# Inverse of the delta rule's triangular matrices: two heads share one stationary matrix, the one as a lower, the other as a transposed upper problem

## The diff under test

Heads h and h + 2 are paired (c = 0, 1). Heads 0 and 1 are handled as before; of heads 2 and 3 the transposed problem is solved, which is upper triangular. Lower and strictly upper triangle share one 128x128 matrix: `pairs[t]` holds `lt` of head c plus L of head c + 2. One tile `both[t]` of eight matrices holds the inverses: its first half `inv[t]` the lower X of heads 0 and 1 and the transposed X of heads 2 and 3, its second half `turned[t]` the lower X of heads 2 and 3 and the transposed X of heads 0 and 1.

- `level_one`: two products a step in place of four; the moving operand `mixed` takes even column blocks from head c and odd column blocks from head c + 2, 128 columns in all. The mask, now symmetric (m or its transpose) for n of 1 and more, keeps for each column block what belongs to it.
- `mix` (new, on ScalarE, for levels 1 to 5): copies `mixed` of `turned[t]`, 256 elements a partition, into the second half of `t1[s % 2]`. It waits for the update of the same chunk one level before, and for `level_two` of two steps before.
- `level_two`: four products of 128 columns a step in levels 1 to 5, in place of eight of 64; in level 6 four of 64 columns as before, with `turned[t]` on one side.
- `level_mask`: 256 elements in place of 512. `level_update`: two operations of 256 elements as before, on the `mixed` pattern; in level 6 two of 128 in place of one of 256.
- `first_inverse`: reads bank "lt" itself, five operations of 256 elements and one of 1024, in place of four of 512; the four copies of `lt` by ScalarE go.
- The copies of "yg" stand after the `mix` of steps 3, 7, 11 and 15. `invT` and `wT` become functions that pick the half of `both`; other buffers in `ring[2]` move.

```diff
+        else:
+            c[:, CN["lvl"] + n * P:CN["lvl"] + (n + 1) * P] = m | m.T
...
-        lt = [by_heads(y[:, t, 0:DW]) for t in range(T)]
+        pairs = [y[:, t, 0:2 * P].rearrange("p (h s) -> p h s", h=2) for t in range(T)]
...
+        both = [ring[2][:, 2 * t * DW:2 * (t + 1) * DW].rearrange("p (s j) -> p s j", j=P) for t in range(T)]
+        inv = [both[t][:, 0:DH, :] for t in range(T)]
+        turned = [both[t][:, DH:2 * DH, :] for t in range(T)]
...
+        def mixed(heads, n, pair=None):
+
+            b = 1 << n
+            ap = heads if pair is None else heads[:, pair, :]
+            blocks = (P if pair is None else P // 2) // b
+            return bass.AP(ap.tensor, ap.offset, [list(heads.ap[0]), [2 * b, blocks], [2 * P + b, 2], [1, b]])
...
-                four(l, "t1", lambda h: lt[t][:, h, :], lambda h: inv[t][:, tok(h)], T * (n - 1) + t)
+                s = T * (n - 1) + t
+                pe.wait_ge(*vacant(l, "t1", s))
+                bank, full = writer(l, "t1", s)
+                for c in range(2):
+                    ins = pe.matmul(bank[:, tok(c)], pairs[t][:, c, :], mixed(inv[t], n, c), start=True, stop=True)
+                ins.then_inc(*full)
...
-                if n > 1:
+                if n < LEVELS - 1:
+                    pe.wait_ge(*after(l, "mixed", s + 1))
+                else:
                     pe.wait_ge(*after(l, "invT", s - T + 1))
...
                 if n < LEVELS - 1:
-                    for h in range(DH):
-                        pe.matmul(bank[:, 64 * h:64 * (h + 1)], by_heads(invT[t])[:, h, :],
-                                  level_cols(t1[s % 2][:, h, :], n, 0), start=True, stop=True)
-                for h in range(DH):
-                    ins = pe.matmul(bank[:, 256 + 64 * h:256 + 64 * (h + 1)], t1[s % 2][:, h, :],
-                                    level_cols(invT[t][:, tok(h)], n, 1), start=True, stop=True)
+                    for c in range(2):
+                        pe.matmul(bank[:, tok(c)], t1[s % 2][:, 2 + c, :], t1[s % 2][:, c, :], start=True, stop=True)
+                    for c in range(2):
+                        ins = pe.matmul(bank[:, tok(2 + c)], t1[s % 2][:, c, :], t1[s % 2][:, 2 + c, :],
+                                        start=True, stop=True)
+                else:
+                    for c in range(2):
+                        pe.matmul(bank[:, tok(c)][:, 64:], turned[t][:, c, :], t1[s % 2][:, c, 64:],
+                                  start=True, stop=True)
+                    for c in range(2):
+                        ins = pe.matmul(bank[:, tok(2 + c)][:, 64:], t1[s % 2][:, c, :], turned[t][:, 2 + c, 64:],
+                                        start=True, stop=True)
...
-                copy_out(l, "lt", lt[0], 0)
-                copy_out(l, "lt", lt[1], 1)
...
+                def mix(s):
+
+                    n, t = 1 + s // T, s % T
+                    if n > 1:
+                        act.wait_ge(*after(l, "invT", s - T + 1))
+                    else:
+                        act.wait_ge(*after(l, "inv0", t + 1))
+                    if s >= 2:
+                        act.wait_ge(*filled(l, "up", s - 2))
+                    act.activation(t1[s % 2][:, 2:4, :].rearrange("p c (k w b) -> p (c k) w b", w=2, b=1 << n),
+                                   mixed(turned[t], n), ACT.Copy).then_inc(*did("mixed"))
...
-                link(tt(by_heads(inv[t]), dn[t % 2], every(lvl[:, 0, :]), ALU.mult))
-                link(tt(by_heads(inv[t]), every(ident), by_heads(inv[t]), ALU.subtract))
-                dve.wait_ge(*emptied(l, "lt", t))
-                link(tt(by_heads(invT[t]), lt[t], every(lvl[:, LEVELS, :]), ALU.mult))
-                tt(by_heads(invT[t]), every(ident), by_heads(invT[t]), ALU.subtract).then_inc(*did("inv0"))
+                dve.wait_ge(*filled(l, "lt", t))
+                bank, free = reader(l, "lt", t)
+                lt, d = by_heads(bank[:, :]), dn[t % 2]
+                tt(pairs[t], lt[:, 0:2, :], d[:, 2:4, :], ALU.add)
+                tt(inv[t][:, 2:4, :], lt[:, 2:4, :], every(lvl[:, LEVELS, :], 2), ALU.mult)
+                tt(turned[t][:, 2:4, :], lt[:, 0:2, :], every(lvl[:, LEVELS, :], 2), ALU.mult).then_inc(*free)
+                tt(inv[t][:, 0:2, :], d[:, 0:2, :], every(lvl[:, 0, :], 2), ALU.mult)
+                link(tt(turned[t][:, 0:2, :], d[:, 2:4, :], every(lvl[:, 0, :], 2), ALU.mult))
+                tt(both[t], every(ident, 8), both[t], ALU.subtract).then_inc(*did("inv0"))
...
-                tt(t1[s % 2], by_heads(bank[:, :]), every(lvl[:, n, :]), ALU.mult).then_inc(*free)
+                tt(t1[s % 2][:, 0:2, :], bank[:, 0:2 * P].rearrange("p (c j) -> p c j", c=2), every(lvl[:, n, :], 2),
+                   ALU.mult).then_inc(*free)
...
+                    part = lambda c: bank[:, 2 * c * P:2 * (c + 1) * P].rearrange(
+                        "p (g w b) -> p g w b", w=2, b=1 << n)
+                    cols = mixed(inv[t], n)
+                    tt(cols, cols, part(0), ALU.subtract).then_inc(*did("inv"))
+                    cols = mixed(turned[t], n)
+                    tt(cols, cols, part(1), ALU.subtract).then_inc(*did("invT"))
```

More of the change, by code:

```diff
@@ L232 @@
     "gg_ln": 1, "e_last": 1, "e_own": 1, "e_start": 1, "conv0": 12, "g_exp": 1, "ss_go": 4, "ss_k": 4, "eg": 4,
-    "decay": 4, "sq": 4, "ss_o": 4, "ln_sq": 4, "pad": 1, "gu": 4, "rs_go": 4, "rs_k": 4, "dn_low": 4, "dt_up": 4,
-    "kdec": 4, "kb": 4, "qt": 4, "y_att": 4, "rs_o": 4, "ln_rs": 4, "g_abs": 1, "silu": 24, "gg_abs": 1,
+    "decay": 4, "sq": 4, "mixed": 20, "ss_o": 4, "ln_sq": 4, "pad": 1, "gu": 4, "rs_go": 4, "rs_k": 4, "dn_low": 4,
+    "dt_up": 4, "kdec": 4, "kb": 4, "qt": 4, "y_att": 4, "rs_o": 4, "ln_rs": 4, "g_abs": 1, "silu": 24, "gg_abs": 1,
     "gcum_in": 1, "x_own": 1, "x_last": 1, "x_cross": 1, "gcol": 1, "kd": 1, "gla_in": 1, "gm": 1, "conv": 12,
-    "gstate": 3, "ny_gla": 4, "d_arg": 4, "masked": 4, "inv0": 4, "inv": 20, "invT": 24, "state": 3, "y_rec": 4,
+    "gstate": 3, "ny_gla": 4, "d_arg": 4, "masked": 4, "inv0": 4, "inv": 24, "invT": 24, "state": 3, "y_rec": 4,
     "ln_mean": 4, "ln_done": 4,
@@ L2076, in block_two @@
         ka2 = ka[:, :, :].rearrange("p a s -> p (a s)").rearrange("p (c t b j) -> p c t b j", c=2, t=T, b=2)
[L2077 to L2080, removed]
+        both = [ring[2][:, 2 * t * DW:2 * (t + 1) * DW].rearrange("p (s j) -> p s j", j=P) for t in range(T)]
+        inv = [both[t][:, 0:DH, :] for t in range(T)]
+        turned = [both[t][:, DH:2 * DH, :] for t in range(T)]
+        squares = [ring[2][:, n * DW:(n + 1) * DW] for n in range(4, 8)]
         attT = [by_heads(gqk[:, t, :]) for t in range(T)]
@@ L2099, in every, with invT, wT @@
             return ap.unsqueeze(1).to_broadcast([P, n, ap.shape[-1]])
-        def level_cols(ap, n, odd):
-            return ap.rearrange("p (g two b) -> p g two b", two=2, b=1 << n)[:, :, odd, :]
+        def invT(t, h):
+            return turned[t][:, 2 + h, :] if h < 2 else inv[t][:, h, :]
+        def wT(t, h):
+            return both[t][:, h if h < 2 else h + 2, :]
+        def mixed(heads, n, pair=None):
[3 more added lines that the diff above has]
+            return bass.AP(ap.tensor, ap.offset, [list(heads.ap[0]), [2 * b, blocks], [2 * P + b, 2], [1, b]])
         def first_weights(sp):
@@ L2287, in turn_w @@
                 pe.wait_ge(*after(l, "kb", t + 1))
-                four(l, "wT", lambda h: kn[:, t, h, :], lambda h: by_heads(invT[t])[:, h, :], t - 1)
+                four(l, "wT", lambda h: kn[:, t, h, :], lambda h: invT(t, h), t - 1)
             def solve(l, t):
@@ L2295, in solve @@
                 for h in range(DH):
-                    ins = pe.matmul(bank[:, tok(h)], by_heads(invT[t])[:, h, :], vb[:, t, h, :],
+                    ins = pe.matmul(bank[:, tok(h)], invT(t, h), vb[:, t, h, :],
                                     start=h == 0, stop=not t and h == DH - 1)
@@ L2301, in solve @@
                     for h in range(DH):
-                        ins = pe.matmul(bank[:, tok(h)], wT[t][:, h, :], st[:, h, :], start=False, stop=h == DH - 1)
+                        ins = pe.matmul(bank[:, tok(h)], wT(t, h), st[:, h, :], start=False, stop=h == DH - 1)
                 ins.then_inc(*full)
@@ L2669, in run_scalar @@
                 z_tanh(l, "N3", 0, 0, NW1, 20)
-                copy_out(l, "lt", lt[2], 2)
                 z_tanh(l, "N3", 1, 0, NW1, 21)
-                copy_out(l, "lt", lt[3], 3)
                 z_tanh(l, "N3", 2, 0, NW1, 22)
                 z_tanh(l, "N3", 3, 0, NW1, 23)
-                for t in range(T):
-                    copy_out(l, "yg", actT[:, DH:KD, tok(t)], t, scale=prm[:, l, PC2["glag"]:PC2["glag"] + 1])
+                def mix(s):
[8 more added lines that the diff above has]
+                                   mixed(turned[t], n), ACT.Copy).then_inc(*did("mixed"))
+                for s in range(T * (LEVELS - 2)):
+                    mix(s)
```

(15 more changed lines are left out.)

## The computation

```python
    kk = jnp.einsum("bhnid,bhnjd->bhnij", k_beta, kc)
    lower = jnp.eye(c, dtype=f32) + jnp.where(strict, kk * decay, 0.0)
    rhs = jnp.concatenate([vc * bc[..., None], k_beta * jnp.exp(G)[..., None]], axis=-1)
    uw = lax.linalg.triangular_solve(lower, rhs, left_side=True, lower=True)
    u, w = uw[..., :dv], uw[..., dv:]
```

## The kernel as it stood

| | |
|---|---|
| time, median of 3 runs (lowest to highest) | 2100.92 us (2100.28 to 2102.86) |
| the profiled execution: its time, its span | 2102.94 us, 2101.1 us |
| mean granted clock of TensorE, as a share of full speed | 0.958 |
| busy share of the span: TensorE, its weight loads | 94%, 57% |
| busy share of the span: VectorE, ScalarE, GpSimd | 38%, 21%, 21% |
| steps of the inverse (first `level_one` to first `solve`), layer 1 | 1554.78 to 1616.51 us |
| the same, layer 2 | 1950.13 to 2011.86 us |

### Profiler output for the unedited kernel

How to read it: one execution, slowest core, us unless ns; L and a number is a source line. 1 busy time by engine, 2 the same in 40 slices (tenths; PEclk the granted TensorE clock), 3 DMA queues, 4 the chain that set the end, 5 groups by cost and what they waited for, 6 DMA issues and landing times.

```text
span 2101.1 us, 25762 instructions
## 1 busy us (share of the span) xinstructions
PE 1967.9 (94%) x10102; PEld 1192.8 (57%) x10102; DVE 802.2 (38%) x1957; ACT 448.8 (21%) x1213; POOL 433.2 (21%) x463
## 2 busy tenths in 40 slices
PE   7999997999996999897989996999999989999997
PEld 4566555555553566555545553546679544556973
DVE  2735345122113734436212123235554323455534
ACT  4333211111112333210111111122310112232011
POOL 0101302433431101311324331001330000024000
PEclk9999897999997999997989998999899999999999
DMA  5121067999933121065999965120020021101100
GB/s 214 35 83 41 0 272 276 422 395 366 375 141 148 54 83 41 1 270 183 415 400 387 393 257 212 40 80 31 31 81 1 32 90 73 48 31 71 41 1 40
DMA packets 52824, 323.39 MB, mean 154 GB/s; under 512 B 20876, under 2 KB 22188, under 8 KB 29920
## 3 DMA queue, kind: packets, MB, share of 16 engines
q1 hardware_dynamic: 33344, 292.28, 35.2%
q0 software_dynamic: 19360, 29.45, 3.9%
HBM read 404.21 MB, written 30.93 MB: 207 GB/s over the span
## 4 chain that ended last, share of the span: by engine, by line
PE 87%; DVE 5%; DMA 4%; ACT 1%; issue 1%; POOL 0%; SPq 0%; POOLq 0%; DVEq 0%; ACTq 0%
PE bank L932 14%; PE bank L562 14%; PE bank L2188 11%; PE bank L2174 8%; PE bank L950 8%; PE bank L574 4%; PE bank L2159 4%; DMA b_nat<-xn_rows,b_rows_ix 3%; PE bank L2349 3%; PE bank L2340 3%; PE bank L548 2%; PE bank L2280 2%; PE bank L914 2%; PE bank L2277 2%; PE bank L2151 1%
## 5 line engine op out<-in xcount | busy, mean ns | idle before, releaser
L932 PE MATMUL bank<-b_arena,b_nat 128*64 128x256 f32 x3008 | 345.8, 383 | 3.7 <-DVE b_nat L1412 3.7
L562 PE MATMUL bank<-b_arena 128*128 128x512 f32 (+2 forms) x768 | 308.6, 556 | 2.6 <-issue 2.2
L932 PEld LDWEIGHTS bank<-b_arena,b_nat 128*64 128x64 f32 x3008 | 219.2, 139 | 154.1 <-issue 61.0
L1412 DVE TENSOR_TENSOR b_nat<-bank,b_prm 128x512 f32<-128x512 f32 x94 | 65.1, 693 | 438.3 <-PE bank L914 330.3
L2188 PE MATMUL bank<-b_actT,b_ring 128*128 128x512 f32 x512 | 224.0, 594 | 0.0
L562 PEld LDWEIGHTS bank<-b_arena 128*128 128x128 f32 x768 | 145.3, 194 | 137.2 <-issue 107.4
L950 PE MATMUL bank<-b_arena,b_ebuf 128*64 128x512 f32 x752 | 185.4, 614 | 1.9 <-ACT b_ebuf L1253 1.9
L2174 PE MATMUL bank<-b_ring,b_actT 128*128 128x384 f32 (+1 forms) x512 | 177.1, 504 | 7.6 <-DVE b_actT L3028 7.6
L2188 PEld LDWEIGHTS bank<-b_actT,b_ring 128*128 128x128 f32 x512 | 96.0, 190 | 114.9 <-issue 113.8
L1385 POOL DMA_INDIRECT y_rows<-b_va,b_rows_ix x94 | 95.8, 1019 | 313.4 <-ACT b_va L1261 305.7
L2174 PEld LDWEIGHTS bank<-b_ring,b_actT 128*128 128x128 f32 x512 | 98.8, 196 | 78.6 <-issue 33.0
(11 more groups left out here) (363 smaller groups left out, 2577.8 us busy)
## 6 DMA issues: line engine op xcount, KB each, us to landing
b_arena<-in_w SPq DMA_DIRECT2D x64, 2048.0 KB, 15.0
b_arena<-in_w SPq DMA_DIRECT2D x64, 1024.0 KB, 17.1
b_ring<-in_w_t SPq DMA_DIRECT2D x8, 2048.0 KB
b_arena<-in_w SPq DMA_DIRECT2D x8, 1536.0 KB, 15.8
b_ring<-in_w_n2b SPq DMA_DIRECT2D x6, 1536.0 KB
b_arena<-in_w_out SPq DMA_DIRECT2D x4, 2048.0 KB
b_arena<-y_rows SPq DMA_DIRECT2D x8, 1024.0 KB, 7.9
b_ring<-in_w_out SPq DMA_DIRECT2D x4, 2048.0 KB
```

Source lines behind the costliest of these rows:

```text
L562: ins = pe.matmul(bank[:, 0:width], actT[:, k, tok(i)], w[:, k, :], start=k == 0, stop=k == KD - 1)
L932: ins = pe.matmul(psum[2 + b % 2][f * CAP:(f + 1) * CAP, 0:256], xgT[:, b % 2, k % 4, k // 4, :], w[:, k, f, :], start=k == 0, stop=k == K ...
```

## Forecast, written ahead of the run

TensorE alone was taken to bound the inverse levels, by its number of products with their own stationary matrix. Savings of 26.8 + 1.8 - 0.6 = 28.0 us a layer, 56.0 in two, gave 2045 us, range 2041 to 2060.

## Measured

Change in run time: -2.7%.

The changed kernel takes 2044.07 us (median of 4 runs, 2042.86 to 2047.7) against 2101.69 us of the kernel before (4 runs): a ratio of 0.9729, 95% interval 0.9712 to 0.9746. The forecast was 2045 us, range 2041 to 2060.

The account below looks back on a forecast made before the run.

Parts of the forecast that it names:

- TensorE, levels 1 to 6: `level_one` and `level_two`: 0.1115 us a record; levels 1 to 5 save 26.8 us a layer, level 6 1.8.
- The start: Before the first `level_two`: TensorE idle 0.90 us in place of 0.28, awaiting the mask; costs 0.6 us a layer.
- VectorE: Mask and two updates take 1.15 us a step against TensorE's 1.34: hidden, 0.19 us to spare.
- ScalarE: 20 `mix` copies a layer, 0.4 to 0.6 us each, over 1.1 us of cover: no cost on the path.
- `first_inverse`: Before the levels: a few tenths of a us more per tile, 4 us of cover before `level_one`; no cost.
- The sum: Both layers' inverse levels: 26.8 + 1.8 - 0.6 = 28.0 us a layer, 56.0 in two; median 2045 us.
- VectorE as the limit: Masks and updates set the steps, from 0.06 us more per operation: 2050 to 2081 us; chance 0.08.
- Slow gapped operand: `level_one`'s interleaved moving operand could take 0.223 us a record, 21 us over 48 steps: 2066 us; chance 0.04.
- Slower by `mix`: ScalarE's strided copy sets the step if over 2.7 us; at 3 us, 2111 us; chance 0.02.
- Clock: Waits for masks lower TensorE's clock to 1.2 GHz; 12 records take 2.68 us: no change, 2100 us; chance 0.03.

Follow-up runs that it names:

- five copies: Kernel after with four more 256-element ScalarE copies ahead of each `mix` copy, into unread buffers: 2060.29 us, 0.9804 of the kernel before.
- kernel after, second group: Kernel after, nothing altered, measured again beside the later experiments: 2044.49 us, 0.9731 of the kernel before.
- three ScalarE copies: Kernel after with two more 256-element ScalarE copies ahead of each `mix` copy, into unread buffers: 2048.13 us, 0.9746 of the kernel before.

## Review

### Why the prediction was right

**TensorE, levels 1 to 6.** The price of 0.1115 us a record held: a step of 1.34 us, 296 records in 34.03 us with the gap where 552 took 61.73. The cause is shown from both sides: fewer columns without fewer products gave nothing, two more products a step gave back 9.91 us a layer. Whether the load of the matrix or something else that each product brings sets the price is not separated: every product of these steps loads its own.

**The start.** Forecast 0.90 us idle in place of 0.28. The eight records from 1548.63 end at about 1549.52, and the next start is 1550.42: 0.90. That VectorE's last gate is the cause is shown by moving it.

**VectorE.** Forecast 1.15 us a step, 0.19 to spare. The added operations put it at 1.12 and 0.22. The price of 418 ns for the alternating pattern held (421 for masks, 418 for the updates of 256, read in layer 2). VectorE is busy for 26.61 of 34.03 us, 78%, where about 85% was expected.

**ScalarE.** Forecast 0.4 to 0.6 us for a copy; it is 422 ns alone, and two more per step stay hidden. The two rows behind these bounds are not copies, as the forecast calls them, but a square (L1098) and an exponential (L2611); the copy lies between them all the same.

**`first_inverse`.** Forecast an end of the last one 4 us ahead of need. Its one operation of 1024 elements, beside GpSimd's products, took 2.17 us; the rows of VectorE, the counterpart of the earlier trace rows:

```profile
1539.29 2.22 DVE L2863 TENSOR_TENSOR b_ring<-b_qkv,b_lvl 128x256 f32<-128x256 f32 x2
1541.54 2.17 DVE L2863 TENSOR_TENSOR b_ring<-cn,b_ring 128x1024 f32<-128x1024 f32 x1
```

It ends at 1543.71, 4.9 us ahead of the first `level_one`. In the kernel before this was 4.6 us (1550.15 to 1554.78): the last tile was not 0.25 us slower, as reckoned, but ends 0.3 us earlier against its need.

**The sum.** 28.0 us a layer was forecast, 27.7 measured, 55.4 in both. The measured difference of the medians, 57.6 us, lies 2 us above; the first block alone moves by more than that from one profile to the next. That 2044.07 comes within 1 us of the forecast is therefore partly luck: the steps gave 0.6 us less than forecast, and about 2 us that the steps do not explain made up for it and for a base that was 0.8 us too low.

**The rivals.** VectorE as the limit: not so, with 0.22 us to spare; with one more operation of 256 elements it sets half of the steps. Slow gapped operand: not so, 0.44 us for four records. Slower by `mix`: not so; it would have needed more than the five copies that were tried. Clock: with five copies TensorE stands idle for 3.34 of 39.20 us, in four waits of about 0.5 us after the first longer one, and with 256 more elements on VectorE it is held for 0.11 us in half of the steps; the granted clock stays at 1.00 in both (the second kernel below):

```profile
1551.78:1590.98 39.20, 35.86 (x297) 34.02 (x296) 26.62 (x69) 33.98 (x105) 0.00 (x0) 1.00 0.15 54
```

```profile
1551.67:1587.40 35.73, 34.73 (x297) 34.05 (x296) 32.92 (x93) 11.29 (x25) 0.00 (x0) 1.00 0.16 60
```

The swing between clock levels that the Trainium skill, "TensorE: Matmul & The Clock Gate", section "A second HAM failure mode: psum-queue depth-cycling", tells of did not come with waits of this length. Longer ones were not tried.

### What to carry to other kernels

Where each product loads its own stationary matrix, count such products, not columns: here one of 64 columns cost as much as one of 128. This holds only for narrow products: with 512 columns a record of the kernel after takes 0.43 us (eight from 1588.97 to 1592.40). Two triangular problems, one of them transposed, fit one square matrix and halve that count. Before moving work to an engine with cover, put a spare operation on it: the step length shows how much cover is left.

### What the hardware showed beyond expectation

Small ScalarE operations in a row are cheaper than had been assumed: copies of 256 elements take 0.42 us alone and start 0.31 us apart without waits, where 0.35 was reckoned; VectorE's 0.42 and 0.33 us came as forecast. And TensorE's granted clock differed between profiles in a first block that is the same in all: the stretch of 101 records shown above took from 32.04 us at 1.00 (kernel after, second group) to 35.07 us at 0.90 (three ScalarE copies). These 3.0 us are part of the 6.9 us by which the start of this block moved between the same two profiles.
